# 512-column weight slabs for gates and branches, and query and key norms on 264 columns

**Profiler page.** How to read it: one execution, slowest core, us unless ns; L and a number is a source line. 1 busy time by engine, 2 the same in 40 slices (tenths; PEclk the granted TensorE clock), 3 DMA queues, 4 the chain that set the end, 5 groups by cost and what they waited for, 6 DMA issues and landing times.

```text
span 785.8 us, 12187 instructions
## 1 busy us (share of the span) xinstructions
PE 746.3 (95%) x4397; PEld 513.9 (65%) x4397; DVE 367.9 (47%) x853; ACT 297.0 (38%) x737; POOL 95.5 (12%) x161
## 2 busy tenths in 40 slices
PE   3699999999999989999979999999999999999997
PEld 3376687777785767888867888887634344444444
DVE  1365458776774087585999411022322223122214
ACT  3213237765675223666967001011512112221212
POOL 3321011121110113430110100000010000000000
PEclk9799999999999999999999999999999999999999
DMA  9996356879785621349999885566799999999992
GB/s 318 313 347 204 119 177 179 262 259 324 229 309 179 216 60 57 115 140 361 330 319 346 281 334 181 173 240 254 280 411 419 420 425 420 417 423 418 424 410 74
DMA packets 94214, 219.44 MB, mean 279 GB/s; under 512 B 11925, under 2 KB 67821, under 8 KB 80200
## 3 DMA queue, kind: packets, MB, share of 16 engines
q1 hardware_dynamic: 78928, 181.71, 63.3%
q0 software_dynamic: 7840, 31.67, 12.3%
q10 hardware_dynamic: 7384, 5.25, 2.1%
HBM read 207.07 MB, written 13.22 MB: 280 GB/s over the span
## 4 chain that ended last, share of the span: by engine, by line
PE 71%; issue 7%; DMA 7%; ACT 6%; DVE 6%; ACTq 1%; SPq 1%; POOLq 1%; POOL 0%; DVEq 0%
PE bank L1719 16%; PE bank L2046 13%; PE bank L1951 7%; PE bank L2070 7%; PE bank L1637 4%; PE bank L1959 4%; PE bank L2089 3%; PE bank L1933 3%; DMA conv_out<-in_w_mod 3%; PE bank L1715 2%; PE bank L1673 2%; DMA arena<-in_state_ssm 2%; ACT arena L1055 1%; PE bank L1862 1%; DMA h_normed<-h_scratch,token_rows 1%
## 5 line engine op out<-in xcount | busy, mean ns | idle before, releaser
L1719 PE MATMUL bank<-h_normed,weight_ring 128*128 128x264 f32 x1024 | 238.9, 390 | 4.4 <-ACT arena L1061 2.9
L1719 PEld LDWEIGHTS bank<-h_normed,weight_ring 128*128 128x128 f32 x1024 | 192.5, 191 | 39.8 <-issue 3.5
L2046 PE MATMUL bank<-arena,h_normed 128*64 128x512 f32 x176 | 77.3, 594 | 0.0
L1951 PE MATMUL bank<-y_T,weight_ring 128*128 128x264 f32 x256 | 59.1, 394 | 0.4 <-DVE y_T L1484 0.4
L1951 PEld LDWEIGHTS bank<-y_T,weight_ring 128*128 128x128 f32 x256 | 49.6, 194 | 9.3 <-issue 0.5
L1567 DVE SCALAR_TENSOR_TENSOR x_residual<-bank,modulation,x_residual 128x256 f32<-128x256 f32 x64 | 28.8, 484 | 55.4 <-PE bank L2089 55.4
L1560 DVE TENSOR_TENSOR arena<-arena,bank 128x512 f32<-128x512 f32 x8 | 8.5, 1062 | 98.5 <-PE bank L2046 98.5
L1055 ACT ACTIVATE arena<-conv_out,early_small 128x128 f32<-128x128 f32 x128 | 38.3, 388 | 15.5 <-DVE arena L1447 10.2
L1637 PE MATMUL bank<-identity,arena 128*128 128x128 f32 (+5 forms) x218 | 31.6, 287 | 13.2 <-ACT arena L879 9.6
L2046 PE MATMUL bank<-weight_ring,h_normed 128*64 128x512 f32 x144 | 42.0, 594 | 0.0
L1637 PEld LDWEIGHTS bank<-identity,arena 128*128 128x128 f32 (+5 forms) x218 | 26.4, 152 | 22.1 <-issue 17.0
(11 more groups left out here) (384 smaller groups left out, 1204.3 us busy)
## 6 DMA issues: line engine op xcount, KB each, us to landing
weight_ring<-in_w_in SPq DMA_DIRECT2D x36, 1024.0 KB, 6.3
weight_ring<-in_w_mod SPq DMA_DIRECT2D x22, 1024.0 KB, 9.6
arena<-in_w_up SPq DMA_DIRECT2D x12, 1024.0 KB, 20.1
weight_ring<-in_w_down SPq DMA_DIRECT2D x12, 1024.0 KB, 23.1
arena<-in_w_gate SPq DMA_DIRECT2D x10, 1024.0 KB, 18.1
weight_ring<-in_w_gate SPq DMA_DIRECT2D x10, 1024.0 KB, 15.5
arena<-in_state_ssm POOLq DMA_DIRECT2D x8, 1024.0 KB, 10.4
out_ssm_sample<-arena POOLq DMA_DIRECT2D x8, 1024.0 KB, 8.0
```

Source lines behind the costliest of these rows:

```text
L1719: ins = mm(ps[:, 0:T], w, hT[:, c, :], start=c == 0, stop=c == KD - 1)
L1951: ins = mm(ps[:, 0:T], w, yT[:, c, :], start=c == 0, stop=c == NXB - 1)
L2046: ins = mm(banks[i][BLK * e:BLK * e + BLK, :], xg[:, 4 * h + c, BLK * e:BLK * e + BLK], ws[e][c], start=h == 0 and c == 0, stop=h == 1 and ...
```

**Timings so far.**

- time, median of 3 runs: 787.95 us (785.74 to 788.14)
- profiled execution: 787.34 us, span 785.8 us
- TensorE (PE) busy: 746.3 us, 95%
- VectorE (DVE) busy: 367.9 us, 47%
- ScalarE (ACT) busy: 297.0 us, 38%
- chain of waits: PE 71%, issue 7%, DMA 7%, ACT 6%, DVE 6%
- moved by DMA: 219.44 MB, mean 279 GB/s
- granted TensorE clock: 0.987

**Computes.**

```python
proj = h @ w['w_in']
q, k, v, fl, z, xbc, dtr, ga, gb = split_cols(proj, IN_SIZES)
q = rms_norm(q.reshape(b, l, N_HEADS, HEAD_DIM), w['g_q'])
k = rms_norm(k.reshape(b, l, N_KV_HEADS, HEAD_DIM), w['g_k'])
...
o_att = forgetting_attention(q, cf[:, cf.shape[1] - l:], qpos, k_all, v_all, cf)
y_ssm, ssm_new, conv_new = mamba2_branch(z, xbc, dtr, ssm0, conv0, w)
m = jax.nn.sigmoid(ga) * (o_att @ w['w_pa']) + jax.nn.sigmoid(gb) * (y_ssm @ w['w_pb'])
x = x + gt1 * (m @ w['w_o'])
h2 = rms_norm(x, w['g_norm2']) * (1 + sc2) + sh2
x = x + gt2 * grouped_moe(h2, w_router, b_router, w['w_gate'], w['w_up'], w['w_down'])
```

**Change tried.** Gates, first and second branch use slabs of 4 row blocks by 512 columns, in contiguous pieces of 2 KB instead of 1 KB. Gates and first branch need two such slabs for four tiles, the second branch four for four tiles. The norms' four products write to the four 32-partition quarters of one bank, Sqrt and reciprocal work on that one tile of 264 columns, and four products with a selection matrix spread the rows back to 128 partitions (`kb`, `qb`), where VectorE scales each tile from PSUM. The selection matrix is built by GpSimd at the start. The bank turns begin at 4 and 5 so that later jobs keep their banks.

```diff
--- before.py
+++ after.py
@@ -42,6 +42,7 @@
 SW = 256
 SLOT = KD * SW
 NSLOT = 6
+WW = 512
 NBANK = 7
 BLK = 64
 XW = 3 + NP + 4 * NS
@@ -89,6 +90,7 @@
         work = sb("conv_work", [128, 4 * T + 2 * XW + 2 * XO])
         rs = work[:, 0:4 * T].rearrange("p (g t) -> p g t", g=4)
         cw = work[:, 4 * T:4 * T + 2 * XW + 2 * XO]
+        head_rows_bc = work[:, T:T + 128]
         attT = sb("att_T", [128, KD, T])
         u = sb("conv_out", [128, NCB, T])
         xa = cw[:, 0:2 * XW].rearrange("p (s k) -> p s k", s=2)
@@ -238,10 +240,9 @@
 
         jobs = [("cT",)] + [("xt", a, f) for a in range(3) for f in range(2)]
         jobs += [("vecs",), ("mod", 1), ("ssq", 0), ("modt", 1), ("mod", 0), ("modt", 0), ("cst", 0), ("cst", 1), ("fd",)]
-        jobs += [("k", i) for i in range(4)] + [("q", 0), ("ft",), ("q", 1)] + [("kn", i) for i in range(4)]
-        jobs += [("q", i) for i in range(2, 5)] + [("qn", i) for i in range(4)]
-        jobs += [("q", i) for i in range(5, 8)] + [("v", 0)] + [("qn", i) for i in range(4, 8)]
-        jobs += [("v", i) for i in range(1, 4)]
+        jobs += [("k", i) for i in range(4)] + [("q", 0), ("ft",), ("q", 1), ("kn", 0), ("q", 2)]
+        jobs += [("kb", i) for i in range(4)] + [("q", 3), ("q", 4), ("qn", 0), ("q", 5)] + [("qb", i) for i in range(4)]
+        jobs += [("q", 6), ("q", 7), ("v", 0), ("qn", 1), ("v", 1)] + [("qb", i) for i in range(4, 8)] + [("v", 2), ("v", 3)]
         jobs += [("kt", a) for a in range(3)] + [("vt", a) for a in range(3)]
         for c in range(8):
             jobs += [("s", c, 0), ("s", c, 1)]
@@ -291,10 +292,10 @@
         NOBANK = {"ss", "sm", "ssm", "ys", "sc", "lg", "lgt", "zs"}
 
         bank_of, at_bank = {}, [0] * NBANK
-        turned = 0
+        turned = 4
         for n, j in enumerate([j for j in jobs + late if j[0] not in NOBANK]):
             if j == ("bt", 0):
-                turned = 1
+                turned = 5
             b = (n + turned) % NBANK if j not in late else (2, 3, 4, 0, 1, 5)[late.index(j)]
             at_bank[b] += 1
             bank_of[j] = (b, at_bank[b])
@@ -310,13 +311,17 @@
             k = j[0]
             if k == "mod":
                 return [("mod", 4 * j[1] + i) for i in range(4)]
-            if k in ("q", "k", "v", "xbc", "z", "g"):
-                base = {"q": 0, "k": COL_K, "v": COL_V, "xbc": COL_X, "z": COL_Z, "g": COL_G}[k]
+            if k == "g":
+                return [("wide", COL_G + WW * (j[1] // 4), h) for h in range(2)]
+            if k == "pa":
+                return [("pa", j[1] // 4, h) for h in range(2)]
+            if k in ("q", "k", "v", "xbc", "z"):
+                base = {"q": 0, "k": COL_K, "v": COL_V, "xbc": COL_X, "z": COL_Z}[k]
                 return [("in", base + SW * (j[1] // 2))]
-            if k in ("pa", "o"):
+            if k == "o":
                 return [(k, j[1] // 2)]
             if k == "pb":
-                return [(k, j[1] // 2, 0), (k, j[1] // 2, 1)]
+                return [(k, j[1] // 4, h) for h in range(4)]
             return []
 
         loads, last_user = [], {}
@@ -361,7 +366,7 @@
             home = ring[:, r * SLOT:(r + 1) * SLOT] if r < NSLOT else \
                 (attT[:].rearrange("p c t -> p (c t)")[:, 0:SLOT] if r == NSLOT else
                  u[:, 12:24, :].rearrange("p c t -> p (c t)")[:, 0:SLOT])
-            return home.rearrange("p (k n) -> p k n", k=2 if s[0] == "mod" else KD)
+            return home.rearrange("p (k n) -> p k n", k={"mod": 2, "wide": 4, "pa": 4, "pb": 4}.get(s[0], KD))
 
 
         cond_in = sem("conditions_landed")
@@ -601,7 +606,7 @@
             for s in loads:
                 if s == ("in", COL_K):
                     load_small()
-                if s == ("pb", 3, 0):
+                if s == ("pb", 1, 2):
                     bk, use = bank_of[("yn",)]
                     sp.wait_ge(bank_filled[bk], use)
                     load_expert(0)
@@ -626,16 +631,18 @@
                     sp.dma_start(dst, wmod[:, c:c + 2, 4 * SW * m:4 * SW * m + 4 * SW]).then_inc(slot_full[r], 16)
                 elif s[0] == "in":
                     sp.dma_start(dst, win[:, :, s[1]:s[1] + SW]).then_inc(slot_full[r], 16)
+                elif s[0] == "wide":
+                    sp.dma_start(dst, win[:, 4 * s[2]:4 * s[2] + 4, s[1]:s[1] + WW]).then_inc(slot_full[r], 16)
                 elif s[0] == "o":
                     sp.dma_start(dst, wo[:, :, c0:c0 + SW]).then_inc(slot_full[r], 16)
                 elif s[0] == "pb":
-                    sp.dma_start(dst, wpb[:, KD * s[2]:KD * s[2] + KD, c0:c0 + SW]).then_inc(slot_full[r], 16)
+                    sp.dma_start(dst, wpb[:, 4 * s[2]:4 * s[2] + 4, WW * s[1]:WW * s[1] + WW]).then_inc(slot_full[r], 16)
                 else:
 
                     dv = dst.rearrange("p (m s) n -> p s m n", s=2)
                     for h in range(2):
                         for q in range(2):
-                            sp.dma_start(dv[64 * h:64 * h + 64, q], wpa[h, q, :, :, c0:c0 + SW])\
+                            sp.dma_start(dv[64 * h:64 * h + 64, q], wpa[h, q, :, 2 * s[2]:2 * s[2] + 2, WW * s[1]:WW * s[1] + WW])\
                               .then_inc(slot_full[r], 16)
 
             def filled_by(job):
@@ -728,6 +735,12 @@
             link(g.memset(wr32[:, :, NE:32], 0.0))
             link(g.tensor_tensor(fold[:, 0:NE], ident[:, 0:NE], ident[:, 32:32 + NE], ALU.add))
             link(g.tensor_tensor(fold[:, NE:NE + 1], ident[:, 64:65], ident[:, 96:97], ALU.add))
+            for p in range(2):
+                spread = head_rows_bc[:, 64 * p:64 * p + 64]
+                picked = [ident[:, 32 * i + 16 * p:32 * i + 16 * p + 1].to_broadcast([128, 64]) for i in range(4)]
+                link(g.tensor_tensor(spread, picked[0], picked[1], ALU.add))
+                link(g.tensor_tensor(spread, spread, picked[2], ALU.add))
+                link(g.tensor_tensor(spread, spread, picked[3], ALU.add))
             link(g.memset(xa[:, :, 0:3], 0.0))
             link(g.memset(psT[:], 0.0))
             link(g.memset(pn[:], 0.0), consts)
@@ -951,8 +964,8 @@
                     release(act, fn(qkT[:, j[1] + (8 if k == "k" else 0), :], ps[:, 0:T], ACT.Copy), j)
                 elif k in ("qn", "kn"):
                     if k == "qn":
-                        act.wait_ge(qk_ready, 1 + j[1] // 4)
-                    release(act, fn(rs[:, j[1] % 4, :], ps[:, 0:T], ACT.Sqrt, bias=epsc[:], scale=1.0 / HD), j)
+                        act.wait_ge(qk_ready, 1 + j[1])
+                    release(act, fn(rs[:, 0, :], ps[:, 0:T], ACT.Sqrt, bias=epsc[:], scale=1.0 / HD), j)
                 elif k == "v":
                     release(act, fn(vT[:, j[1], :], ps[:, 0:T], ACT.Copy), j)
                 elif k in ("kt", "vt"):
@@ -1319,20 +1332,19 @@
                                          lft[0:NS, 2:3, :].to_broadcast([NS, NS, NH]),
                                          bm8[:].rearrange("p (b h) -> p b h", b=NS), ALU.mult), lfn_ready)
                 elif k in ("kn", "qn"):
-                    c0 = 8 if k == "kn" else 4 * (j[1] // 4)
-                    base = j[1] - j[1] % 4
-                    if j[1] % 4 == 0:
-                        for i in range(4):
-                            read_out(dve, (k[0], base + i))
-                        link(v.tensor_tensor(u[:, 0:4, :], qkT[:, c0:c0 + 4, :], qkT[:, c0:c0 + 4, :], ALU.mult), qk_sq)
-                    elif j[1] % 4 == 3:
-                        for i in range(4):
-                            read_out(dve, (k, base + i))
-                        link(v.reciprocal(rs[:], rs[:]))
-                        col = gqk[:, 1:2] if k == "kn" else gqk[:, 0:1]
-                        link(v.scalar_tensor_tensor(qkT[:, c0:c0 + 4, :], qkT[:, c0:c0 + 4, :], col, rs[:],
-                                                    ALU.mult, ALU.mult), qk_ready)
-                        if j == ("qn", 7):
+                    c0 = 8 if k == "kn" else 4 * j[1]
+                    for i in range(4):
+                        read_out(dve, (k[0], 4 * j[1] + i))
+                    link(v.tensor_tensor(u[:, 0:4, :], qkT[:, c0:c0 + 4, :], qkT[:, c0:c0 + 4, :], ALU.mult), qk_sq)
+                    read_out(dve, j)
+                    link(v.reciprocal(rs[:, 0, :], rs[:, 0, :]), qk_sq)
+                elif k in ("kb", "qb"):
+                    ps, c = filled(dve, j), j[1] + (8 if k == "kb" else 0)
+                    col = gqk[:, 1:2] if k == "kb" else gqk[:, 0:1]
+                    release(dve, v.scalar_tensor_tensor(qkT[:, c, :], qkT[:, c, :], col, ps[:, 0:T], ALU.mult, ALU.mult), j)
+                    if j[1] % 4 == 3:
+                        dve.sem_inc(qk_ready, 1)
+                        if j == ("qb", 7):
 
                             dve.wait_ge(qbd_zero, 1)
                             for h in range(2):
@@ -1707,7 +1719,8 @@
                         ins = flip(ps[:, 144 + 32 * i:176 + 32 * i], x)
```

(29 more changed lines are left out.)

**Forecast.** TensorE was taken to bound the kernel, 95% busy, so only its busy time and few idle gaps count. Norms -3.7, gates and first branch -2, stall +5.2 summed to -0.5 us: 787.5 us, range 784 to 792.

**Outcome.** The kernel now needs 0.8% more time.

| | before | after |
|---|---|---|
| time, median of 12 runs | 787.74 us (782.75 to 792.04) | 791.90 us (788.25 to 795.89) |
| ratio to before, 95% interval | | 1.008, 1.0048 to 1.0111 |
| span of the profiled execution | 785.8 us | 788.8 us |
| TensorE busy | 746.3 us | 745.3 us |
| VectorE busy | 367.9 us | 354.9 us |

A forecast was written before the change was run, and what follows sets the result against it.

The forecast's parts named there:

- The stall: Second branch, ahead of tile 4: TensorE stands still about 5.2 us for two slabs asked for after tile 3.
- The forecast's way to a much slower kernel: Second branch: w_o slabs share transfers, stall 10 us; without the gates' gain 794 us; slower by over 0.3%: chance 0.28.
- The clock: Second branch, tiles 4 to 7: no term for lower clock behind the standstill, only about 5.2 us of standstill counted.
- Gates and first branch: TensorE's idle gaps behind ScalarE's state loads: 2 KB pieces bring back a third of 6 us, -2 us.
- Norms: Norm products: six sets take 3.0 us instead of 6.0, the 0.91 us wait goes, 0.2 added: -3.7 us.
- The reciprocal: Norms on VectorE: 264 columns instead of 1056, 1.7 us instead of 6.75, in a chain hidden behind one query tile.
- The forecast's sum: Whole kernel: norms -3.7, gates and first branch -2, second branch's stall +5.2, together -0.5 us.

The follow-up runs named there:

- in the second: The changed kernel, unaltered, timed again later against the kernel before: 791.83 us, ratio 1.0104 (1.0072 to 1.0135).

**Why the prediction was wrong.**

**The cause.** The changed kernel is 0.8% slower (ratio 1.008, 1.0048 to 1.0111) because of the second branch alone, which computes eight tiles of output. Four slabs of 512 columns serve four tiles, the ring has six slots, and so the last two slabs of tiles 4 to 7 can only be asked for when tile 3 is done. TensorE waits 6.2 us for them and then runs below full clock. Those slabs alone, put into the kernel before, cost 8.6 us by the medians (ratio 1.013, 1.0081 to 1.0179); the change without them took 782.57 us against 785.54 of before.

**The stall: right in mechanism, its size 1 us too small.** The forecast had TensorE stand still for 5.2 us ahead of tile 4, from a landing 6.7 us after asking, the median of two slabs asked for together. A median of two is the middle between them, and TensorE waits for the second: the wait was 6.2 to 6.3 us in three traces. Luck kept the miss small. The pair that the forecast was read from, in pieces of 1 KB, landed in 5.1 and 8.3 us; counted with the second, the stall would have been forecast at some 7 us. The wide pair landed in 5.1 and 7.4 us. The forecast's way to a much slower kernel was that the two slabs of the next matrix (`w_o`) asked for right behind would share the transfer engines and stretch the stall to 10 us. That did not happen: the `w_o` pair landed in 11.1 us at the median, and the pair ahead of it landed in 6.2.

**The clock: missing in the sum, and the step that failed most.** The forecast priced the standstill at its own length and the work behind it at full speed. But the granted clock, 1.00 in the ten microseconds ahead, was 0.69 over the ten with the stall, and tiles 4 to 7 took 30.28 us instead of 28.65 (31.44 and 31.61 in two other traces). With TensorE kept busy on products that nobody reads, the clock stayed at 1.00, these tiles took 28.72 us, and the kernel took 788.28 us against 791.83 of the changed one timed beside it: 3.5 us by the medians, of which the two traces show 2.9 in these tiles. The Trainium skill, TensorE: Matmul & The Clock Gate, section HAM oscillation — how this bites in real kernels, states that a wait for a transfer between two bursts of matmuls can throttle the array so that the next burst starts cold. The traces agree: 1.6 to 3.0 us lost behind a wait of 6.2 to 6.3 us.

**Gates and first branch: -2 us forecast, nothing measured.** The forecast let 2 KB pieces shorten the chain of state loads behind which ScalarE ran late. With the norms alone the kernel took 782.62 us, with norms and wide gate and first-branch slabs 782.57, though the runs of either scatter by 5 us and more, so the times alone don't exclude 2 us. TensorE's waits there were 2.0 and 1.6 us without the wide slabs and 1.9 and 1.6 us with them. State loads took 11.1 us from issue to landing without and 11.4 us with them. A gap of 2.9 us of before was absent from the profile after, which looked like this gain, but it was absent with narrow slabs as well. What removed it stays open: the gaps of this stage sum to 6.0 us in the profile before, to 3.6 and 4.9 in the two others with narrow slabs here, and to 3.3 to 4.6 in the five with wide ones. The two kernels with the old norms have the longest, which is a hint and no more.

**Norms: -3.7 us forecast, -2.9 us timed with an interval that includes zero, -1.5 us in the trace.** The forecast let the products run side by side on quarters of the array, 0.5 us for each set of four. They do run side by side, but a set takes 0.61 to 0.66 us from its start to the next job's, and the first of the sets that spread the rows back 0.98 us. That sums to 4.1 us for the six sets, and 0.2 us of wait, instead of 5.7 us (forecast as 6.0) and 0.9 us of wait: 2.2 us less. The new sets also break up long runs of query and value tiles, which the forecast put at nothing; by the starts in the two traces that adds 0.7 us in all (3.78 and 7.34 us, for instance, against 10.90 in one piece), and leaves 1.5 us. From the head rows' transposes to the first scores it went from 49.8 us to 48.3. The reciprocal was forecast at 1.7 us and took 1.80, down from 6.75, and it hid behind the query tile but for 0.2 us.

**The sum with measured terms:** norms -1.5 to -2.9, gates 0, stall +6.3, clock +3.5 gives +6.9 to +8.3 us, or +5.0 to +7.8 with the 1.6 to 3.0 us that the traces show for the clock. The forecast's sum was -0.5. Every term of it was too favourable; by the timed runs the clock, put at nothing, is the largest part of the miss, and the gates' 2 us are the next. The kernel took 0.8% or 6.3 us more in the first comparison (4.2 us by the medians), and 1.0104 (1.0072 to 1.0135), or 8.1 us, in the second (8.4 by the medians).

**The cheapest remedy shown.** TensorE waited for all four slabs before tile 4, of which two had landed long before. With a wait for each slab just before its first row block, the same slabs and transfers gave 785.29 us, ratio 1.0013 (0.9979 to 1.0046). It did not fall quite to the 782.57 us of the narrow second branch: 0.9 us of wait was left, the two intervals overlap, and the rest was not pursued.

**What to carry to other kernels.**

Count how many slots of a ring one group of work holds and how many the next needs at once: when the two sums exceed the ring, a group's last load can't be asked for before the group ahead is done, and its whole latency is exposed, however few the bytes. Wider pieces for weights that nobody waited for brought nothing here. When a busy TensorE is made to wait some microseconds, add to the wait what the lower clock costs behind it, and wait for each operand where it is first read.

**What the runs showed of the hardware.**

A stall of 6.2 to 6.3 us of TensorE cost 1.6, 2.8 and 3.0 us more behind it in three traces, the first and the last of one kernel. The difference is when the clock fell: it was already at 0.50 from 484 to 485 us with the work back at 487.40, and still at 1.00 there with the work back at 488.87. With 5.5 us of idle products in the same gap the loss was absent. Twelve useless matmuls thus made the kernel 3.5 us faster. A wait of 0.9 us in the midst of that work, with the slabs waited for one by one, left the granted clock at 1.00. Yet behind a gap of 0.4 us and a run of products on 16 or 32 columns, tiles 0 to 3 took 30.1 to 31.7 us in six traces and 28.72 in two; what decides that was not looked into.

Four products on row quarters in four banks, and four on column quarters in one bank, take about 0.6 us together, where one whole product takes 0.45.

Pairs of 1 MB slabs with nothing else moving went faster in pieces of 2 KB than in pieces of 1 KB: 403 GB/s over the four microseconds from 482 us in the changed kernel's trace, 366 over the four from 490 us in the trace of before, and 400 to 401 against 363 to 365 in four other traces. Those of 1 KB are slabs of the next matrix, but the second branch's own pair in pieces of 1 KB also moved at no more than 348 to 375 GB/s in the microseconds from 476 to 480 us before. The pair of 2 KB pieces landed in 5.1 and 7.4 us, that of 1 KB in 5.1 and 8.3. Beside the state loads this showed nothing: over the 102 us from 340 to 442 us DMA moved 321 GB/s with wide gate and first-branch slabs and 326 with narrow ones.
